# Silu as one ScalarE activation of its own function, in place of a Tanh activation and a VectorE product

## What was changed

Each SiLU is one activation with the function Silu; the product on VectorE goes, and the constants that took out the factor 2 become 1. The last product of LRU turns from a scalar_tensor_tensor into a tensor_tensor. The scheduler's table numbers change: Tanh and Silu get 18, Ln and Exp get 6 (before, Exp had none, which let it follow any table at no cost in the scheduler's estimate).

```diff
-        tab = 0 if func == AF.Tanh else (6 if func == AF.Ln else (2 if func == AF.Sigmoid else None))
+        tab = 18 if func in (AF.Tanh, AF.Silu) else (6 if func in (AF.Ln, AF.Exp) else (2 if func == AF.Sigmoid else None))
...
-                self.act(w["sg"][:, 0:n], pg[:, 0:n], AF.Tanh, [pgb], [wb_["sg"]], scale=0.5)
-                self.stt(w["sg"][:, 0:n], w["sg"][:, 0:n], 1.0, pg[:, 0:n], ALU.add, ALU.mult, [wb_["sg"], pgb], [wb_["sg"]])
-                self.stt(self.lru_out[:, g, c0:c1], w["sg"][:, 0:n], 0.5, w["h"][:, 0:n], ALU.mult, ALU.mult,
-                         [wb_["h"], wb_["sg"]], [])
+                self.act(w["sg"][:, 0:n], pg[:, 0:n], AF.Silu, [pgb], [wb_["sg"]])
+                self.tt("dve", self.lru_out[:, g, c0:c1], w["sg"][:, 0:n], w["h"][:, 0:n], ALU.mult,
+                        [wb_["h"], wb_["sg"]], [])
...
-                self.act(w["th"][:, 0:n], cvt[:, 0:n], AF.Tanh, [cvb], [wb_["th"]], scale=0.5)
                 if j == 2:
-                    self.stt(w["vf"][:, 0:n], w["th"][:, 0:n], 1.0, cvt[:, 0:n], ALU.add, ALU.mult,
-                             [wb_["th"], cvb], [wb_["vf"]])
+                    self.act(w["vf"][:, 0:n], cvt[:, 0:n], AF.Silu, [cvb], [wb_["vf"]])
                     yield
                     continue
-                self.stt(cvt[:, 0:n], w["th"][:, 0:n], 1.0, cvt[:, 0:n], ALU.add, ALU.mult, [wb_["th"], cvb], [cvb])
+                self.act(cvt[:, 0:n], cvt[:, 0:n], AF.Silu, [cvb], [cvb])
...
-            self.act(w["th"][:, 0:n], pg[:, 0:n], AF.Tanh, [pgb], [wb_["th"]], scale=0.5)
-            self.stt(w["sgate"][:, 0:n], w["th"][:, 0:n], 1.0, pg[:, 0:n], ALU.add, ALU.mult, [wb_["th"], pgb], [wb_["sgate"]])
+            self.act(w["sgate"][:, 0:n], pg[:, 0:n], AF.Silu, [pgb], [wb_["sgate"]])
```

More of the change, by code:

```diff
@@ L522, in _consts @@
         self.gnwh = sb("gnwh", [128, 1])
-        self.ts("dve", self.gnwh[:], self.vecs[:, V_GNW:V_GNW + 1], 0.5, None, ALU.mult, None, [cb], [cb])
+        self.ts("dve", self.gnwh[:], self.vecs[:, V_GNW:V_GNW + 1], 1.0, None, ALU.mult, None, [cb], [cb])
         self.hb = sb("hb", [128, 16])
@@ L605, in _gdn_scalars @@
         self.ts("dve", self.nbeta[:], self.beta[:], -1.0, None, ALU.mult, None, [gb], [gb])
-        self.ts("dve", self.betah[:], self.beta[:], 0.5, None, ALU.mult, None, [gb], [gb])
+        self.ts("dve", self.betah[:], self.beta[:], 1.0, None, ALU.mult, None, [gb], [gb])
         tmp = sb("gs_tmp", [128, NT, 8])
@@ L755, in ws @@
             d["rt"] = sb("grt%d" % i, [128, nn])
-            d["th"] = sb("gth%d" % i, [128, nn])
             d["kq"] = sb("gkq%d" % i, [128, nc_, 2, 128], BF16)
@@ L863, in gdn_stream @@
                 self.mm(p2[:, 0:n], self.onesb[:], w["sq"][:, 0:n], True, True, [cb, wb_["sq"]], [p2b])
-                self.act(w["rt"][:, 0:n], p2[:, 0:n], AF.Ln, [p2b], [wb_["rt"]], bias=4.0 * EPS)
+                self.act(w["rt"][:, 0:n], p2[:, 0:n], AF.Ln, [p2b], [wb_["rt"]], bias=EPS)
                 self.act(w["rt"][:, 0:n], w["rt"][:, 0:n], AF.Exp, [wb_["rt"]], [wb_["rt"]], scale=-0.5)
```

## The program it belongs to

```python
lru_xc, lru_conv_new = causal_depthwise_conv(lru_x, lru_conv_buf, lru_conv_w)
...
h, lru_h_new = rg_lru(lru_xc, ...)                     # sigmoid gates, exp, sqrt(-expm1(2 log_a)), scan
lru_out = h.astype(x.dtype) * jax.nn.silu(lru_gate)

qkv, gdn_conv_new = causal_depthwise_conv(gdn_qkv, gdn_conv_buf, gdn_conv_w)
qkv = jax.nn.silu(qkv).astype(jnp.float32)
q, k, v = jnp.split(qkv, [GDN_KEY_W, 2 * GDN_KEY_W], axis=-1)
q = l2_normalize(q.reshape(B, T, GDN_HEADS, GDN_DK)) * (GDN_DK ** -0.5)
k = l2_normalize(k.reshape(B, T, GDN_HEADS, GDN_DK))
...
o, S_new = gated_delta_rule_chunked(q, k, v, g, beta, gdn_S0.astype(jnp.float32))
o = o * lax.rsqrt(jnp.mean(o * o, axis=-1, keepdims=True) + NORM_EPS) * gdn_norm_w.astype(jnp.float32)
o = o * jax.nn.silu(gdn_gate.astype(jnp.float32).reshape(B, T, GDN_HEADS, GDN_DV))
```

## The kernel as it stood

| | |
|---|---|
| Median of three runs | 2010.33 us (2009.85 to 2062.44) |
| Profiled execution, span of its slowest core | 2009.6 us |
| Granted TensorE clock over the span | 0.791 |
| Busy: PE, DVE, ACT, POOL | 1325.9, 1249.6, 1048.4, 779.1 us |
| GDN, 700 to 1000 us: PE, DVE, ACT, POOL busy of 300 us | 198.26, 200.92, 174.44, 104.55 us |
| LRU (mostly), 1330 to 1700 us: the same of 370 us | 215.39, 275.53, 223.69, 240.99 us |
| Merge, 1700 to 1900 us: the same of 200 us | 200.00, 41.35, 36.13, 50.62 us |
| ACT table loads | 109, of 1283 ns each, 139.8 us |
| Chain that ended last, by engine | PE 37%, DVE 21%, issue 21%, ACT 10% |

### One profiled run, no edit

The page is one execution under the profiler, slowest core; times in us unless marked ns, Lnnn a source line. Parts: engine busy times, 40 slices in busy tenths (PEclk is TensorE's granted clock), DMA queues, the critical chain, the costliest instruction groups (busy, mean ns, idle before and its releaser), DMA issues.

```text
span 2009.6 us, 33137 instructions; the slowest of 8 cores (1990.9 to 2009.6 us)
## 1 busy us (share of the span) xinstructions
PE 1325.9 (66%) x8494; PEld 745.4 (37%) x8494; DVE 1249.6 (62%) x2447; ACT 1048.4 (52%) x2201; POOL 779.1 (39%) x957
## 2 busy tenths in 40 slices
PE   1447657676675586675576676555664557999986
PEld 0325335344343254353244344232221223444432
DVE  1646785867666757756766856847879882221255
ACT  2236656567555557555566465565676761111135
POOL 1024314434324343244245145136778783222225
PEclk9767777778777767677787677878887878999978
DMA  4330000301010201010200100002010003122067
GB/s 103 95 64 1 23 21 12 74 4 43 1 43 1 43 3 44 1 43 1 32 12 9 37 1 12 12 4 42 11 18 15 6 6 54 32 43 43 1 182 245
DMA packets 42805, 72.17 MB, mean 36 GB/s; under 512 B 3479, under 2 KB 21015, under 8 KB 42395
## 3 DMA queue, kind: packets, MB, share of 16 engines
q1 hardware_dynamic: 30526, 46.42, 7.9%
q0 software_dynamic: 12096, 23.63, 7.4%
HBM read 74.94 MB, written 18.73 MB: 47 GB/s over the span
## 4 chain that ended last, share of the span: by engine, by line
PE 37%; DVE 21%; issue 21%; ACT 10%; DMA 5%; POOL 4%; DVEq 1%; POOLq 0%; ACTq 0%; SPq 0%
PE ps L367 35%; DVE s_gcv L398 7%; DVE s_lxc L398 2%; DVE s_gpy L384 2%; ACT L379 2%; PE ps L371 2%; DVE s_lh L728 1%; ACT s_gpt L403 1%; POOL s_lbb L384 1%; DMA yp<-s_xn 1%; ACT s_gcv L379 1%; DMA s_wout<-wout 1%; DMA s_xt<-xp 1%; ACT s_gth L379 1%; DVE s_gvn L398 1%
## 5 line engine op out<-in xcount | busy, mean ns | idle before, releaser
L367 PE MATMUL ps<-s_xn,s_gw 128*128 128x512 bf16 (+1 forms) x1280 | 325.2, 416 | 55.9 <-ACT s_grt L379 10.8
L398 DVE SCALAR_TENSOR_TENSOR s_gcv<-ps,s_vecs,s_gcv 128x509 f32<-128x509 f32 (+4 forms) x360 | 226.7, 656 | 57.3 <-ACT s_gcv L379 42.7
L367 PEld LDWEIGHTS ps<-s_xn,s_gw 128*128 128x128 bf16 x1280 | 131.2, 113 | 223.8 <-issue 151.5
L367 PE MATMUL ps<-s_gpy,s_gpt 128*128 128x128 bf16 x1568 | 164.9, 236 | 56.2 <-DVE s_gpy L384 18.3
L384 POOL TENSOR_TENSOR s_gsq<-s_gcv 128x512 bf16<-128x512 f32 (+1 forms) x80 | 80.4, 1018 | 282.0 <-DVE s_gcv L398 246.8
L384 DVE TENSOR_TENSOR s_gpy<-ps,s_gpy 128x512 bf16<-128x512 f32 (+1 forms) x208 | 135.8, 659 | 82.0 <-PE ps L367 79.2
L398 DVE SCALAR_TENSOR_TENSOR s_mt<-s_ms,ps 128x512 f32<-128x512 f32 (+1 forms) x80 | 48.6, 608 | 195.9 <-PE ps L367 194.6
L406 POOL CAST s_s<-s_s 128x128 bf16<-128x128 f32 x128 | 37.7, 296 | 338.3 <-DVE s_s L398 155.2
L379 ACT ACT_TABLE_LOAD x109 | 139.8, 1283 | 43.5 <-PE ps L367 20.6
L367 PE MATMUL ps<-s_gsq,s_onesb 128*128 128x512 bf16 (+1 forms) x80 | 38.4, 499 | 170.0 <-DVE s_gdn_out L398 111.4
L367 PEld LDWEIGHTS ps<-s_gpy,s_gpt 128*128 128x128 bf16 x1568 | 112.4, 106 | 83.8 <-issue 81.2
(11 more groups left out here) (209 smaller groups left out, 3214.6 us busy)
## 6 DMA issues: line engine op xcount, KB each, us to landing
s_xt<-xp SPq DMA_DIRECT2D x16, 512.0 KB, 7.1
s_gw<-winr POOLq DMA_DIRECT2D x32, 256.0 KB, 5.0
o_sgs<-s_snew SPq DMA_DIRECT2D x32, 256.0 KB, 2.5
s_xn<-xp SPq DMA_DIRECT2D x16, 512.0 KB, 6.4
yp<-s_xn SPq DMA_DIRECT2D x16, 512.0 KB, 4.1
s_mw<-winr POOLq DMA_DIRECT2D x16, 256.0 KB, 4.4
s_lwx<-winr POOLq DMA_DIRECT2D x8, 256.0 KB, 3.7
s_lwg<-winr POOLq DMA_DIRECT2D x8, 256.0 KB, 3.7
```

What stands on the lines that cost most here:

```text
L367: self.S.op("pe", lambda e, o=out, l=lhsT, r=rhs, a=start, b=stop: e.matmul(o, lhsT=l, rhs=r, start=a, stop=b), reads=reads, writes=writes ...
L398: e.scalar_tensor_tensor(out=o, in0=a, scalar=s, in1=b, op0=p, op1=q), reads=reads, writes=writes,
```

## Timing with the edit

About level: a run takes 0.34% less time than it did.

The kernel takes 2003.41 us in the median of seven runs, against 2010.57 us before; the ratio is 0.9966, with a 95% interval from 0.9952 to 0.9979. So it is faster by a third of a per cent, 7 us, where 60 us were forecast. Ratios here leave out runs that a second, slower state of the chip had lengthened.

What follows compares the result with a forecast made beforehand. No single engine was taken to bound GDN and LRU, but VectorE the heads of segment rounds. From 2010 us, 58 (GDN products) and 12 (LRU products) went off and 10 (table loads) came on: 1950 us, range 1895 to 2005.

Steps and rivals of the forecast that it cites:

- 58 us in GDN: VectorE at the head of GDN's segment rounds: 70% of the 82 us of q, k and v products on the path.
- 12 in LRU: VectorE in LRU: half of the 23.6 us of products counts, as GpSimd and the scan also limit, 12 us.
- The scheduler knows of it and will group most: ScalarE in GDN and LRU: Exp mostly grouped with Ln; about 16 added loads, 20 us, half counted, 10 us.
- The way to the other side: 40 decays and 40 LRU Exps each switch tables there and back: 160 loads, 205 us, half counted; about 2043 us.

Runs made afterwards that it cites:

- a second order: Kernel before planned with the ScalarE estimate 0.01 us shorter, that order kept, products struck out, Exps behind Silu as Tanh: 1965.46 us, ratio 0.9781.
- a third: Kernel before planned with the scheduler told of Exp's table, that order kept, products struck out, Silu for Tanh, real Exps: 2009.12 us, ratio 0.999.

## Afterwards

### Why the prediction was wrong

The main cause: taking the products off VectorE was worth 50 us, and 42 of them were given back when the scheduler planned the changed program with its new table numbers. With the order of before kept, the products struck out and the Exps behind Silu replaced by Tanh, which Silu's table has, the kernel took 1961 us; planned anew, with real Exps, which Silu's table does not have, it took 2003. Of these 42 us, 23 fell away when the 80 Exps of the decay and of LRU were Tanhs in the new plan, too; the other 19 are the new order.

The forecast was 2010 - 58 - 12 + 10 = 1950 us. The measured 2003 us lie at the slow end of its range, 1895 to 2005 us, and in the 24% that it gave to a change of under 2%; that does not bear out the sum, which had 60 us of gain where there were 7. Of the 53 us between them, some 20 lie in the products and 32 in what the new plan cost.

**The products on VectorE.** The prediction counted 58 us in GDN, all of it for q, k and v, and 12 in LRU, 70 in all. The mechanism was right and the size was too large: 45 us for 106 us of products in GDN and 4 for 24 in LRU, 50 us in all. In a second order it was 52 us, and in a third, with real Exps and 10 more loads, 36. In GDN the rest of the work had stood beside waits for other engines, and VectorE is now idle in its place.

**ScalarE's passes.** They were taken to be as long with Silu as with Tanh, and were: 561 against 563 ns.

**The table and the plan.** The step that failed is "The scheduler knows of it and will group most", with about 16 more loads of which half count, 10 us. The loads were 8 more, and the price was not in them: planning anew cost 42 us in place of 10, and 29 us when the scheduler's estimate of a ScalarE pass was 0.01 us shorter (1965 to 1995 us). Telling the scheduler alone that Exp belongs to Ln's table made the kernel before, with its Tanh and products, 34 us slower with 4 loads fewer. The price of a load was off too: where the order was kept and the Exps were real, 88 more loads brought the kernel to 2028 us, 0.9% more than before the change, 1.4 us for each in GDN and 0.15 in LRU, and not half of 1.28.

**The order itself.** The sum subtracted and added in the order of before, and had no term for a new one. With Tanh for the 80 Exps, so that none needs a switch from Silu's table, the replanned kernel took 1980 us, and 1988 with the changed estimate; the kept orders took 1961 and 1965. So 19 and 22 us were lost without the Exps. These plans count the 80 passes to Silu's table, where the plan of before left its Exps free of any table; 75 of the 80 had run on the table of a Tanh ahead of them there all the same. A change of 0.01 us in the estimate moves a kernel by 7 to 10 us, which can be part of that, but both kept orders beat both new ones. In these two new plans the 80 Ln passes that begin the norms of q and k start, added up from the traces, 244 and 198 us after the ends of the matmuls that they read, against 153 and 134 us in the kept orders. That this wait is the lost time, and why the plans put it there, is not shown; no run held the other causes fixed.

So the path from before to after is: 50 us less for the products, about 19 more for the new order, about 23 more for the Exps. With the changed estimate it is 52 less, 22 to 24 more and 7 more, from 2016 to 1995 us. The share of the order repeats; that of the Exps is known only to lie somewhere about 7 to 23 us.

The way to the other side that the prediction named, a table that serves neither Exp nor Tanh, 160 loads and 2043 us, was half right: Exp is not in it, Tanh is, and in the old order that made 88 loads and 2028 us.

### What to carry to other kernels

Before a function of ScalarE is replaced, list which other functions now ride on its table for nothing; the loads that are counted need not be its price: here a plan that reckoned with one more table made an otherwise unchanged kernel 34 us slower with 4 loads fewer. Where a list scheduler makes the order, an edit is two changes, the work and the order: to price the work, plan the old program, strike out what went, and keep the order. And repeat a result with an estimate changed by a hair before a difference under one per cent is put down to a cause.

### What the runs showed of the hardware

Silu ran as fast as Tanh, 561 against 563 ns in the mean. The two share a table: with Tanh in place of the decay's Exp, a decay started 0.50 us behind the gate's Silu (530.73 to 531.23 us) with no load between, and LRU, where Silu and Tanh stand mixed, had 29 loads after the change and 28 before. Exp is not in that table: in the same order with real Exps, a load stood between.

A switch of tables cost ScalarE about 1.4 us: in the kernel with before's order and real Exps, a gate starts at 555.06 us and ends at 555.66, the load of 1.28 us starts at 555.67 and the next pass at 556.97, 1.91 us from start to start against 0.50 without the load. The Trainium skill, "ScalarE: Activation LUTs", section "What ACT_TABLE_LOAD costs", gives about 1283 ns for the load, which every run here agrees with, and about 1380 ns of a drain beside it, 2.66 us in all; beside the load the trace shows about 0.13 us, mostly the overlap that the two passes lose, and the measurement decides. The same page of the Trainium skill, section "Table sets: the hidden batching unit", says that exp and tanh share a set, and ln and exp another. The trace agrees: the kernel before the change ran Tanh and Exp behind each other with no load between (858.91 and 859.40 us), and Ln and Exp of the norms too (851.13 and 852.10 us).
